# Expert weights in 2 MB loads with 16 KB pieces: a ring of six double slots in a one-core Trainium2 kernel

## The edit

Two neighbouring chunks of one expert become one load of 2 MB, where each partition gets 16 KB in one piece of memory.

- **Contraction.** The rows that a partition holds must be neighbours in memory. For `w_gu` these are now rows 2p and 2p + 1 of 256 (`gu_v`, j=2), for `w_down` rows 4p to 4p + 3 of 512 (`dn_v`, k=4). The feature-major operands are ordered the same way: the transposes of `X` and the gather's stationary pieces take every second column (`paired`, before: neighbouring columns), the transposes of `SG` every fourth (before: every second). The two column-vector loads and that of the router's weights follow.
- **Slots.** The ring has six double slots: five `WIDE` ones of 16 KB, and one made of two separate 8 KB places (`SPLIT`), into which the two chunks of a pair are loaded by two transfers of 1 MB. Four chunks (12 to 15) go to the once-used places. 16 MB are still loaded ahead.
- **Pairs.** The pair of chunk n is n and n + 2 (the same expert, the next piece). Its slot is free only when all four chunks of the two experts' pairs are used: `pair_free` waits for `used` in steps of 4. A step waits for the whole pair of both experts, since there is one semaphore for the double slot (`landed`, `pair_count`).
- **End.** The last four chunks are loaded singly as before, the last two of them in column halves.

```diff
--- before.py
+++ after.py
@@ -31,7 +31,7 @@
 DFE = 1024
 M = 256
 QE = 4
-RS = 13
+RP = 6
 ALPHA = 2.0 ** 0.25
 NEG = -1e30
 
@@ -129,9 +129,10 @@
     LR = at("LR", R0 + 40, [P, 4, S])
     MEMT = at("MEMT", R0 + 40, [P, 2, D])
     RAW = at("RAW", R0, [P, 2, KT * UC])
-    RING = [at(f"RING{i}", kb, [P, 2048]) for i, kb in enumerate((*(R0 + 8 * i for i in range(8)), 181.5, 189.5, 197.5, 56, 16))]
+    WIDE = [at(f"WIDE{i}", kb, [P, 4096]) for i, kb in enumerate((*(R0 + 16 * i for i in range(4)), 181.5))]
+    SPLIT = [at(f"SPLIT{h}", kb, [P, 2048]) for h, kb in enumerate((56, 16))]
     ONCE = {n: [at(f"ONCE{n}{h}", kb, [P, 1024]) for h, kb in enumerate(kbs)]
-            for n, kbs in ((6, (36, 40)), (11, (44, 32)), (14, (48, 52)))}
+            for n, kbs in ((12, (197.5, 201.5)), (13, (48, 52)), (14, (36, 40)), (15, (44, 32)))}
     QT = at("QT", R0 + 16, [P, 4, S])
     KTT = at("KTT", R0 + 24, [P, 4, S])
     VT = at("VT", R0 + 32, [P, TT, 512])
@@ -693,10 +694,9 @@
         t, g = divmod(f, 2)
         return bank.rearrange("p (f c) -> p f c", c=P), dst[:, 4 * g:4 * g + 4, t * P:t * P + P]
 
-    QUADS, NX = E // QE, len(ONCE)
-    ring_in = [sem(f"ring_in{i}") for i in range(RS)]
+    QUADS = E // QE
+    pair_in = [sem(f"pair_in{i}") for i in range(RP)]
     once_in = {n: sem(f"once_in{n}") for n in ONCE}
-    ringed = [n for n in range(NX + RS) if n not in ONCE]
     row_ps, spread = sem("row_ps"), sem("spread")
     (used, oht, ssr, gth, xsc, su, hm, tp, hc, yh, yl, sct, acc) = (
         sem(n) for n in "used oht ssr gth xsc su hm tp hc yh yl sct acc".split())
@@ -704,8 +704,8 @@
     XG = [SB[0], SB[1], GU[2], GU[3]]
     YB = [SB] * (E // 2 - 1) + [[LIN[2], PV]]
     FB = [LIN[0:2], [LIN[2], PV], TR, SB]
-    gu_v = w_gu[0].rearrange("e (k p) f -> p (e k) f", p=P)
-    dn_v = w_down[0].rearrange("e (i p k) d -> p (e i) (k d)", k=2, p=P)
+    gu_v = w_gu[0].rearrange("e (k p j) f -> p (e k) (j f)", j=2, p=P)
+    dn_v = w_down[0].rearrange("e (i p k) d -> p (e i) (k d)", k=4, p=P)
 
     todo = [("G", 0)]
     for g in range(1, E // 2):
@@ -714,14 +714,26 @@
     order = [(kind, g, c) for kind, g in todo for c in range(16 if kind == "G" else 8)]
     chunks = len(order)
 
-    def ring_place(n):
-
-        return None if n in ONCE else ringed.index(n) if n < NX + RS else n - NX
+    AHEAD = 16
+
+    def pair_of(n):
+
+        m = n // 4 * 2 + n % 2
+        return m if n < AHEAD else m - len(ONCE) // 2
+
+    def home(n):
+
+        r, h = pair_of(n) % RP, n % 4 // 2
+        return SPLIT[h][:, :] if r == len(WIDE) else WIDE[r][:, 2048 * h:2048 * h + 2048]
 
     def weight(n, f):
 
-        r = ring_place(n)
-        return ONCE[n][f // 1024][:, f % 1024:f % 1024 + 512] if r is None else RING[r % RS][:, f:f + 512]
+        return ONCE[n][f // 1024][:, f % 1024:f % 1024 + 512] if n in ONCE else home(n)[:, f:f + 512]
+
+    def pair_count(n):
+
+        r = pair_of(n)
+        return (32 if r % RP == len(WIDE) else 16) * (r // RP + 1)
 
     LAST = E // 2 - 1
     FIN = (0, 2, 3, 1)
@@ -732,40 +744,58 @@
         wait(sp, "w_lo", total)
         wait(sp, "pv", total)
 
-        def load(n):
-            (kind, g, c), r = order[n], ring_place(n)
-            if kind == "G":
-                src = gu_v[:, 8 * (2 * g + c % 2) + c // 2, :]
+        def source(n):
+
+            kind, g, c = order[n]
+            view, per = (gu_v, 4) if kind == "G" else (dn_v, 2)
+            return view[:, per * (2 * g + c % 2) + c // 4, :]
+
+        def load_once(n):
+
+            for h in range(2):
+                if n == 15 and h:
+                    sp.wait_ge(s["lg2"], 1)
+                c = 2048 * (n % 4 // 2) + 1024 * h
+                sp.dma_start(ONCE[n][h][:, :], source(n)[:, c:c + 1024]).then_inc(once_in[n], 16)
+
+        def load_single(n):
+
+            h = n % 4 // 2
+            sp.dma_start(home(n), source(n)[:, 2048 * h:2048 * h + 2048]).then_inc(pair_in[pair_of(n) % RP], 16)
+
+        def load_pair(n):
+
+            r = pair_of(n) % RP
+            if r == len(WIDE):
+                load_single(n)
+                load_single(n + 2)
             else:
-                src = dn_v[:, (2 * g + c % 2) * 4 + c // 2, :]
-            if r is not None:
-                sp.dma_start(RING[r % RS][:, :], src).then_inc(ring_in[r % RS], 16)
-                return
-            for h in range(2):
-                if n == 11 and h:
-                    sp.wait_ge(s["lg2"], 1)
-                sp.dma_start(ONCE[n][h][:, :], src[:, 1024 * h:1024 * h + 1024]).then_inc(once_in[n], 16)
-
-        for n in ringed[:RS - 2]:
-            load(n)
+                sp.dma_start(WIDE[r][:, :], source(n)).then_inc(pair_in[r], 16)
+
+        def pair_free(n):
+
+            m = n // 4 * 2 + n % 2
+            m -= RP + 2 if m < RP + 8 else RP
+            sp.wait_ge(used, m // 2 * 4 + 4)
+
+        for n in (0, 1, 4, 5, 8):
+            load_pair(n)
+        load_once(12)
         wait(sp, "res", total)
-        for n in (*ringed[RS - 2:], 6, 14, 11):
-            load(n)
-
-        def slot_free(n):
-
-            r = n - NX - RS
-            sp.wait_ge(used, (ringed[r] if r < RS else r + NX) + 1)
-
-        for n in range(NX + RS, chunks - 2):
-            slot_free(n)
-            load(n)
+        load_pair(9)
+        for n in (13, 14, 15):
+            load_once(n)
+        for q in range(AHEAD, chunks - 4, 4):
+            for n in (q, q + 1):
+                pair_free(n)
+                load_pair(n)
+        for n in (chunks - 4, chunks - 3):
+            pair_free(n)
+            load_single(n)
         for h in range(2):
             for n in (chunks - 2, chunks - 1):
-                if h == 0:
-                    slot_free(n)
-                src = dn_v[:, (2 * LAST + n % 2) * 4 + 3, :].rearrange("p (k d) -> p k d", k=2)
-                slot = RING[ring_place(n) % RS][:, :].rearrange("p (k d) -> p k d", k=2)
+                src = source(n)[:, 2048:4096].rearrange("p (k d) -> p k d", k=2)
+                slot = home(n).rearrange("p (k d) -> p k d", k=2)
                 c = slice(512 * h, 512 * h + 512)
                 sp.dma_start(slot[:, :, c], src[:, :, c]).then_inc(last_in[h], 16)
         for done, n, t in ((s["fnr"], 1, 0), (s["fnr"], 2, 3), (s["fnr"], 3, 2), (s["fnrm"], 1, 1)):
@@ -1041,9 +1071,13 @@
         for name in ("o", "evA", "evD", "p", "ptA", "ptD", "tx_hi", "tx_lo"):
             wait(pe, name, total)
 
+        def paired(k):
+
+            return slice(k // 2 * 2 * P + k % 2, k // 2 * 2 * P + 2 * P, 2)
+
         def transposed(k, t):
 
-            return T.transpose(TX8[k][:, t * P:t * P + P], X[:, t, k * P:k * P + P], ident)
+            return T.transpose(TX8[k][:, t * P:t * P + P], X[:, t, paired(k)], ident)
 
         def features_made(k):
 
@@ -1107,8 +1141,8 @@
                 for t in range(TT):
                     if d == 0 and t == 2:
                         pe.wait_ge(oht, 2 * p + 2)
-                    T.matmul(o, X2H[:, t, d * P:d * P + P], OHT[:, t, :], start=t == 0, stop=False)
-                    ins = T.matmul(o, X2L[:, t, d * P:d * P + P], OHT[:, t, :], start=False, stop=t == TT - 1)
+                    T.matmul(o, X2H[:, t, paired(d)], OHT[:, t, :], start=t == 0, stop=False)
+                    ins = T.matmul(o, X2L[:, t, paired(d)], OHT[:, t, :], start=False, stop=t == TT - 1)
             ins.then_inc(gth, 1)
 
         def columns(p, scattered):
@@ -1156,7 +1190,7 @@
             if scattered:
                 pe.wait_ge(acc, scattered)
             for f in range(KT):
-                c = slice(f // 2 * 2 * P + f % 2, f // 2 * 2 * P + 2 * P, 2)
+                c = slice(f // 4 * 4 * P + f % 4, f // 4 * 4 * P + 4 * P, 4)
                 ins = T.transpose(TR[f // 4][:, f % 4 * P:f % 4 * P + P], SG[:, c], ident)
                 if f % 4 == 3:
                     ins.then_inc(tp, 1)
@@ -1176,11 +1210,10 @@
 
         def landed(n):
 
-            r = ring_place(n)
-            if r is None:
+            if n in ONCE:
                 pe.wait_ge(once_in[n], 32)
             elif n < chunks - 2:
-                pe.wait_ge(ring_in[r % RS], 16 * (r // RS + 1))
+                pe.wait_ge(pair_in[pair_of(n) % RP], pair_count(n))
 
         def gate_up(g, c, n):
 
@@ -1330,10 +1363,12 @@
             pool.dma_start(win_rpb[q], bass.AP(rpb.tensor, rpb.offset + 15 - q, [[31, 120], [1, 48]])).then_inc(win_in, 16)
         for i in range(2):
             with nc.allow_non_contiguous_dma(reason="a column per partition"):
-                pool.dma_start(LNC[:, i, :], rows[1 + i].rearrange("(k p) -> p k", p=P)).then_inc(lnc_in, 16)
+                pool.dma_start(LNC[:, i, :].rearrange("p (k j) -> p k j", j=2),
+                               rows[1 + i].rearrange("(k p j) -> p k j", p=P, j=2)).then_inc(lnc_in, 16)
         pool.wait_ge(consts_in, 32)
         pool.wait_ge(late_in, 32)
```

(3 more changed lines are left out.)

## What the kernel has to compute

```python
def expert_choice_ffn(x, w_router, w_gate_up, w_down):
    cap = EC_CAPACITY_FACTOR * T // N_EXPERTS          # 64 tokens per expert
    logits = jnp.einsum('btd,de->bte', x, w_router)
    aff = jax.nn.softmax(logits, axis=-1)
    gate, idx = lax.top_k(jnp.swapaxes(aff, 1, 2), cap)
    xs = x[bidx, idx]
    h = jnp.einsum('becd,edf->becf', xs, w_gate_up)    # 16 x 1024 x 2048
    hg, hu = jnp.split(h, 2, axis=-1)
    ye = jnp.einsum('becf,efd->becd', jax.nn.silu(hg) * hu, w_down)   # 16 x 1024 x 1024
    ye = ye * gate[..., None]
    return jnp.zeros_like(x).at[bidx, idx].add(ye)
```

## The kernel as it stood

| | us |
|---|---|
| three runs | 1610.92, 1611.9, 1613.07 |
| median | 1611.9 |
| profiled execution | 1613.0 |
| its span, first to last instruction | 1611.2 |
| PE busy | 1529.3 (95%) |
| DVE busy | 649.0 (40%) |
| ACT busy | 492.0 (31%) |

### Profiler output for the unedited kernel

One profiled execution on the slowest core, in us unless ns is written; L12 is line 12 of the kernel. 1 busy time (PEld: TensorE's weight loads), 2 busy tenths in 40 slices (PEclk: granted clock), 3 DMA queues, 4 the chain that ended last, 5 costly groups with the idle time before them and its releaser, 6 DMA issues.

```text
span 1611.2 us, 19775 instructions
## 1 busy us (share of the span) xinstructions
PE 1529.3 (95%) x7823; PEld 1068.6 (66%) x7823; DVE 649.0 (40%) x989; ACT 492.0 (31%) x798; POOL 136.1 (8%) x186
## 2 busy tenths in 40 slices
PE   7999999999999999999999999997999998898896
PEld 6788688888888888887777778776443343343332
DVE  6566854343343345765424534466001202202103
ACT  5634643322222224334544434333110110010012
POOL 3000000000000001233101111002500000000001
PEclk9999999999999999999999999998999999999998
DMA  7321233233323326233211212339699999999994
GB/s 218 100 79 54 78 92 105 85 98 105 96 89 103 105 78 197 79 105 106 79 40 53 66 53 66 102 130 413 271 420 422 420 421 421 421 421 421 422 422 162
DMA packets 136777, 306.91 MB, mean 190 GB/s; under 512 B 7448, under 2 KB 97440, under 8 KB 112752
## 3 DMA queue, kind: packets, MB, share of 16 engines
q1 hardware_dynamic: 132320, 294.99, 49.1%
q0 software_dynamic: 3792, 10.15, 2.2%
q10 hardware_dynamic: 576, 0.50, 0.1%
HBM read 299.32 MB, written 4.56 MB: 189 GB/s over the span
## 4 chain that ended last, share of the span: by engine, by line
PE 80%; DMA 9%; DVE 5%; issue 2%; ACT 2%; SPq 0%; DVEq 0%; ACTq 0%
PE bank L1983 12%; PE bank L1985 11%; PE bank L1984 11%; PE bank L1198 11%; DMA RING<-w_down 9%; PE bank L1991 4%; PE bank L1993 4%; PE bank L1992 4%; PE bank L1219 3%; PE bank L2032 3%; PE bank L2133 2%; PE bank L2148 2%; PE bank L2002 2%; PE bank L2004 2%; PE bank L2003 2%
## 5 line engine op out<-in xcount | busy, mean ns | idle before, releaser
L1983 PE MATMUL bank<-XH,WH 128*128 128x512 f32 x768 | 303.1, 395 | 4.8 <-DVE XL L1805 2.7
L1985 PE MATMUL bank<-XH,WL 128*128 128x512 f32 x768 | 299.2, 390 | 0.0
L1984 PE MATMUL bank<-XL,WH 128*128 128x512 f32 x768 | 298.8, 389 | 0.0
L1626 DVE TENSOR_TENSOR WL<-RAW,WH 128x2048 fp32r<-128x2048 f32 (+1 forms) x90 | 191.8, 2131 | 128.2 <-ACT WH L1422 128.2
L1198 PE MATMUL bank<-RING,XS 128*64 128x512 f32 x496 | 223.0, 596 | 13.8 <-issue 12.3
L1199 PE MATMUL bank<-RING,XS 128*64 128x512 f32 x504 | 226.9, 597 | 0.0
L1422 ACT ACTIVATE WH<-RAW 128x2048 fp32r<-128x2048 f32 (+1 forms) x90 | 160.0, 1778 | 133.7 <-PE bank L1993 114.6
L1983 PEld LDWEIGHTS bank<-XH,WH 128*128 128x128 f32 x768 | 144.2, 188 | 37.6 <-issue 4.0
L1985 PEld LDWEIGHTS bank<-XH,WL 128*128 128x128 f32 x768 | 144.1, 188 | 30.7
L1984 PEld LDWEIGHTS bank<-XL,WH 128*128 128x128 f32 x768 | 144.4, 188 | 28.8 <-issue 0.2
L1198 PEld LDWEIGHTS bank<-RING,XS 128*64 128x64 f32 x496 | 63.9, 136 | 144.0 <-issue 141.8
(11 more groups left out here) (359 smaller groups left out, 2278.2 us busy)
## 6 DMA issues: line engine op xcount, KB each, us to landing
RING<-w_gu SPq DMA_DIRECT2D x125, 1024.0 KB, 25.2
RING<-w_down SPq DMA_DIRECT2D x62, 1024.0 KB, 25.2
RAW<-w_in SPq DMA_DIRECT2D x66, 512.0 KB, 4.7
RAW<-w_ffn_in SPq DMA_DIRECT2D x44, 512.0 KB, 4.6
RAW<-w_ffn_out SPq DMA_DIRECT2D x20, 512.0 KB, 4.6
RAW<-w_out SPq DMA_DIRECT2D x16, 512.0 KB, 4.7
RAW<-w_branch SPq DMA_DIRECT2D x24, 256.0 KB, 2.9
RAW<-w_memkv SPq DMA_DIRECT2D x8, 512.0 KB, 4.2
```

What stands on the lines that cost most here:

```text
L1626: V.tensor_tensor(WL[:, u % 2, :n], RAW[:, u % 2, :n], WH[:, u % 2, :n].bitcast(F32), ALU.subtract).then_inc(s["w_lo"], 1)
L1983: T.matmul(bank[:, :st.nt], wh[:, k, c], hi, start=k == 0, stop=False)
L1984: T.matmul(bank[:, :st.nt], wh[:, k, c], lo, start=False, stop=False)
L1985: ins = T.matmul(bank[:, :st.nt], wl[:, k, c], hi, start=False, stop=k == st.K - 1)
```

## Expected

The weight stream was taken to bound the kernel until D6 c=5, the last step waiting on a load, then PE. Terms -6.3 + 3.4 + 5.0 + 1.0 + 0.5 = +3.6 us took 1611.9 to 1615.5 us, range 1608.5 to 1620.5.

## On the chip

About level: a run takes 0.43% more time than it did.

The changed kernel takes **1619.2 us** (median of 5 runs, 1615.99 to 1619.67), the kernel before on the same chip 1611.9 (1609.95 to 1613.07): a ratio of 1.0043, interval 1.0028 to 1.0058. A second measurement, first among the experiments, gave 1617.5 us, ratio 1.0033 (1.0021 to 1.0046). So the change costs 5 to 7 us where +3.6 was forecast. The profiled execution was the fastest of its five: 1615.99 us, where that of before took 1613.0, so between the two traces only 3.0 us have to be found. The executions also differ ahead of the experts: the first step of G0 begins at 1136.51 in the trace before and at 1135.18 in this one, so a part of what the change costs is hidden by an earlier start. Counted from the first step, the changed kernel takes 4.3 us more (478.98 against 474.68).

What follows compares the result with a forecast made beforehand.

Steps and rivals of the forecast that it cites:

- Longer pieces: Expert weight stream from first refill to D6 c=7: 16 KB pieces save 0.09 us per pair over 70 pairs, -6.3 us.
- Fewer slots: Ring of 12 MB instead of 13, freed 4 MB at a time: one hole in the stream near 1194, +1.0 us.
- Later refill: First refill waits for the second step's end, not issued as that step begins; delays the whole stream, +3.4 us.
- Pairs at the end: D6 c=5 also waits for the data of c=7, which lands one pair later in the stream: +5.0 us.
- Strides: Transposes of X and first gather, before the first refill: reading every second column costs PE +0.5 us, bounds 0 to 2.4.
- A: Expert weight stream: 16 KB pieces lose the whole fixed part, saving 15.2 us, for 1608.1 us; chance 0.15.
- B: Expert weight stream: 16 KB pieces gain nothing while the other costs stay, +8.9 us, 1620.8 us; chance 0.13.
- C: PE's clock falls in longer idle times; if it strikes D6 c=5 and what follows, 1617 to 1621 us; chance 0.07.

Runs made afterwards that it cites:

- both kernels with the fill: Zero matmuls put ahead of load waits: at eleven group starts of the changed kernel, 1632.3 us; at six of the kernel with pairs only in the middle, 1613.0 us.

## Looking back

### Why the prediction was right, and where it was off

The sign, the place and the mechanism were right: the step at which the bound changes is D6 c=5, forecast at 1563 and found at 1562.29; its wait is ended by a load, PE has no gap behind it, and 2.9 of the 3.0 us between the traces stand there. That 1563 was met so closely is in part luck, since this execution began the experts 1.3 us early. The size came out low: +3.6 against +5.2 and +7.3, 1615.5 us against 1619.2, still inside the range. The term that was mis-sized is the holes.

**Longer pieces, −6.3: measured −4.4.** The undisturbed rate was forecast at 426 to 429 and is 427 GB/s. 2.10 MB take 4.91 us at 427 and 4.98 at 421, 0.07 us less; 84 pairs give 5.9 us. So the piece itself was priced about right. The gain of the whole kernel is smaller because the holes are larger with it: 2.1 and 3.1 us in the two traces of the change, 1.0 with short pieces. 5.9 less 1.1 to 2.1 us is 3.8 to 4.8. The prediction had seen that a faster stream empties earlier, but put the whole hole at 1.0.

**Fewer slots, one hole of +1.0: measured 2.1 and 3.1.** 403 and 395 GB/s at 1180 to 1200, 1.3 us, were in the working. 406 and 413 at 1430 to 1450, and 380 near 1315 in the other trace, were not. "After it PE outruns the stream" is true of the mean, but not about the gathers of G3 and G5, where PE is busy without a break and the stream falls again; that the slots are full there is the likely reason, and no row shows it by itself.

**Later refill, +3.4: right for the issue.** Counted from G0's first step the refill goes out 3.4 us later. Between the two traces it is only 2.1 us later (1142.31, forecast 1144), because this execution began the experts earlier; its half clock ahead of them lasted 6.8 us instead of 10.2. What the end of the kernel pays for the delay alone was measured at 2.3 us, with an interval that includes 3.4.

**Pairs at the end, +5.0: right in size.** The wait alone on the kernel before is 5.0 us of idle time. Undoing it for all blocks from G7 on brings 3.2 us by the medians, 4.8 and 6.0 by the traces. Undoing only the last waits brings 1.3, because D6 c=1 waits for a whole group too, and its block of 7.09 us reaches nearly to D6 c=5. "Further waits of this kind change nothing" holds for the sum, but not for a repair: the wait one step ahead binds as soon as the last one is gone.

**Strides, +0.5: measured 0** (−0.1, with an interval of ±1.6 us). The half microsecond lies in front of PE's first steps and is lost in the spread.

**The sum again.** Counted from the first step, where the strides fall out, the forecast for D6 c=5 is -6.3 + 3.4 + 5.0 + 1.0 = +3.1 us. With 5.9 for the pieces and the holes as found it is -5.9 + 3.4 + 5.0 + 2.1 = 4.6 us for the first trace and 5.6 for the second; they have 4.2 and 5.4. The short pieces by the same terms, 3.4 + 5.0 + 1.0 = 9.4, come to the measured 9.6 (8.3 in the trace). It is an estimate after the fact, but it leaves little for a cause that is not in it.

**The rivals.** A fell. From 1210 to 1300 the queue was busy for 100.6% with 38.41 MB in 3,069 packets, 341 of them small; with 0.3150 us for each piece of 8 KB, those of 16 KB took 0.616 us, an estimate, where A needed 0.611 or less. The interval excludes a gain as well. The Trainium skill (DMA: Bandwidth & Descriptors, Anatomy of one DMA) gives the fit that the prediction set beside A for transfers issued by GpSimd, while these go out on SP's hardware queue; its 4.81 us for 2 MB are below the 4.91 measured. B fell as a mechanism, since the pieces save 4.4; but its sum for all else, +8.9, is what the kernel with short pieces measured, +9.6. The kernel with pairs in the middle shows that there was a gain to be had, only not with pairs at both ends.

C did not come at D6 c=5, where neither trace of the change has a drop after 1.68 and 1.21 us of idle time. It is half open in the middle. The drops come there, four in the first trace and five in the second, after idle times of 2.0 to 2.7 us. "In the middle a slower PE hides behind the stream" is in doubt: in the second trace such a drop is followed by a stretch of 380 GB/s. But the first trace has the same drop and 416 GB/s, and at that step the second was already 1.45 us behind the first, counted from G0's first step. Of the change's eleven runs the six at a clock of 0.987 and above average 1616.7 us, the five at 0.986 and below 1619.4, 2.6 us for 0.002 of clock. In the kernel before, whose trace has no drop in the middle, the 24 of 70 runs at 0.990 average 1612.6 us and the 18 at 0.992 average 1611.5, 1.1 us for as much. So a part of this may be the clock ahead of the experts, and the rest fits drops which make PE late for a gather. But the kernel with pairs in the middle has three drops and no hole, and both kernels with the fill changed more than the clock. Whether a part of the holes is the clock's was not separated.
